# The stages' buffers moved beneath the weights and activations in on-chip memory

## The edit

The permanent tiles are allocated after the stages' buffers. Those open and close in scopes, so the addresses that they used would be free again, and one tile `stages` of 19,712 f32 in each partition, allocated first, holds their place. The order above it is `xT`, `w_hi`, `w_lo`, the raw weights, `resid`, `work` and the small tiles. In each partition the stages' buffers now begin at 0 bytes, `xT` at 78,848, `w_hi` at 95,232, `w_lo` at 128,000, the raw weights at 160,768, `resid` at 185,344, `work` at 193,536 and the small tiles at 201,728. Sizes, numbers of buffers, instructions and semaphores are unchanged; `sigb`, a view of `work`, is made later.

```diff
+ARENA = 19712
...
-        raw = [sbuf(f"w_raw{i}", [P, UNIT]) for i in range(RAW_SLOTS)]
-        w_hi = [sbuf(f"w_hi{i}", [P, UNIT], F32R) for i in range(SPLIT_SLOTS)]
-        w_lo = [sbuf(f"w_lo{i}", [P, UNIT], F32R) for i in range(SPLIT_SLOTS)]
-        resid = sbuf("resid", [P, NB, D])
-        work = sbuf("work", [P, NB, D])
-        xT_both = sbuf("xT", [P, 2, KD, S], F32R)
-        xT = [xT_both[:, 0], xT_both[:, 1]]
...
-                self.sigb = work[:, :, :].rearrange("p b d -> p (b d)").rearrange("p (t n) -> p t n", n=S)
...
             scope.close()
             if st == "x":
                 mem_scope.close()
+
+        sbuf("stages", [P, ARENA])
+        xT_both = sbuf("xT", [P, 2, KD, S], F32R)
+        xT = [xT_both[:, 0], xT_both[:, 1]]
+        w_hi = [sbuf(f"w_hi{i}", [P, UNIT], F32R) for i in range(SPLIT_SLOTS)]
+        w_lo = [sbuf(f"w_lo{i}", [P, UNIT], F32R) for i in range(SPLIT_SLOTS)]
+        raw = [sbuf(f"w_raw{i}", [P, UNIT]) for i in range(RAW_SLOTS)]
+        resid = sbuf("resid", [P, NB, D])
+        work = sbuf("work", [P, NB, D])
+        ident = sbuf("ident", [P, P])
...
+        at["d"].sigb = work[:, :, :].rearrange("p b d -> p (b d)").rearrange("p (t n) -> p t n", n=S)
```

More of the change, by code:

```diff
@@ L308, in build_program @@
                 mem_scope.close()
+        sbuf("stages", [P, ARENA])
[7 more added lines that the diff above has]
+        ident = sbuf("ident", [P, P])
+        minus_half = sbuf("minus_half", [P, 4])
+        gain_g = sbuf("gain_g", [P, D])
+        gain_b = sbuf("gain_b", [P, D])
+        stats = sbuf("stats", [P, NB, 32])
+        pre_names = ("ffn1_pre_g_2", "mem_g_2")
+        pre_gain = {name: sbuf(f"cols_{name}", [P, KD]) for name in pre_names}
+        at["d"].sigb = work[:, :, :].rearrange("p b d -> p (b d)").rearrange("p (t n) -> p t n", n=S)
         ext_dram = {k: nc.dram_tensor(f"ext_{k}", [h, REL], F32, kind="Internal").ap() for k, h in (("a0", A_H), ("a1", A_H), ("c", C_H))}
```

## What the kernel has to compute

```python
def swiglu(x, w_gate_up, w_down):
    g, u = jnp.split(x @ w_gate_up, 2, axis=-1)
    return (jax.nn.silu(g) * u) @ w_down

for i in range(DEPTH):                       # DEPTH = 4
    ...                                      # y = mixer of kind i % 3, over h
    h = layer_norm(DN_ALPHA * h + y, ln1_g[i], ln1_b[i])
    h = layer_norm(DN_ALPHA * h + swiglu(h, ffn_w_gate_up[i], ffn_w_down[i]), ln2_g[i], ln2_b[i])
```

## The kernel as it stood

| what | before |
|---|---|
| time, median of 3 runs | 1964.23 us (1964.18 to 1964.86) |
| profiled execution, its own time | 1965.97 us |
| its span | 1964.2 us |
| TensorE matmul busy | 1900.7 us, 97% |
| VectorE busy | 1264.1 us, 64% |
| ScalarE busy | 902.0 us, 46% |
| mean granted TensorE clock | 0.99 of full speed |
| read from device memory | 343.07 MB, 175 GB/s with the writes |

### Profiler output for the unedited kernel

How to read it: one execution, slowest core, us unless ns; L and a number is a source line. 1 busy time by engine, 2 the same in 40 slices (tenths; PEclk the granted TensorE clock), 3 DMA queues, 4 the chain that set the end, 5 groups by cost and what they waited for, 6 DMA issues and landing times.

```text
span 1964.2 us, 27258 instructions
## 1 busy us (share of the span) xinstructions
PE 1900.7 (97%) x11310; PEld 1644.9 (84%) x11310; DVE 1264.1 (64%) x1797; ACT 902.0 (46%) x1394; POOL 46.6 (2%) x66
## 2 busy tenths in 40 slices
PE   8999999979999998999999999999999999999998
PEld 5978887859888897988897988888888988888886
DVE  3666766646774677675655776577646867547763
ACT  3744443633443464443365444344436555445442
POOL 0000000000000000000000000000000001000000
PEclk9999999989999998999999999999999999999999
DMA  8636555534655733655563655466547345626651
GB/s 257 216 122 212 181 188 166 181 107 164 200 180 187 227 130 125 219 186 181 187 219 128 193 193 189 133 221 188 192 147 241 100 143 177 225 87 204 193 191 66
DMA packets 243840, 345.96 MB, mean 176 GB/s; under 512 B 9133, under 2 KB 207405, under 8 KB 243718
## 3 DMA queue, kind: packets, MB, share of 16 engines
q1 hardware_dynamic: 242704, 343.52, 53.5%
q10 hardware_dynamic: 918, 0.63, 0.1%
q0 software_dynamic: 96, 0.08, 0.0%
HBM read 343.07 MB, written 1.13 MB: 175 GB/s over the span
## 4 chain that ended last, share of the span: by engine, by line
PE 69%; DVE 6%; ACT 1%; issue 1%; POOL 1%; DVEq 0%; POOLq 0%; ACTq 0%
PE bank L423 28%; PE bank L536 15%; PE bank L404 12%; PE bank L534 9%; DVE w_lo L1306 2%; PE bank L533 2%; PE bank L437 1%; PE bank L627 1%; PE bank L592 1%; DVE xT L1311 0%; PE bank L581 0%; DVE stats L1367 0%; ACT w_hi L919 0%; PE bank L869 0%; PE bank L884 0%
## 5 line engine op out<-in xcount | busy, mean ns | idle before, releaser
L1306 DVE TENSOR_TENSOR w_lo<-w_raw,w_hi 128x1024 fp32r<-128x1024 f32 x610 | 718.3, 1220 | 386.4 <-ACT w_hi L919 386.3
L919 ACT ACTIVATE w_hi<-w_raw 128x1024 fp32r<-128x1024 f32 x610 | 610.7, 1051 | 535.6 <-PE bank L423 291.8
L536 PE MATMUL bank<-xT,w_hi 128*128 128x512 f32 x1512 | 538.8, 396 | 0.0
L534 PE MATMUL bank<-xT,w_lo 128*128 128x256 f32 x1728 | 446.4, 279 | 0.0
L534 PEld LDWEIGHTS bank<-xT,w_lo 128*128 128x128 f32 x1728 | 325.7, 188 | 18.7
L536 PEld LDWEIGHTS bank<-xT,w_hi 128*128 128x128 f32 x1512 | 283.7, 188 | 58.4
L423 PE MATMUL bank<-w_hi,xT 128*128 128x256 f32 (+2 forms) x1280 | 301.8, 327 | 8.3 <-DVE w_lo L1306 7.5
L404 PE MATMUL bank<-xT,w_hi 128*128 128x256 f32 x1536 | 287.0, 288 | 2.1 <-ACT b_silu_r L1123 2.1
L404 PEld LDWEIGHTS bank<-xT,w_hi 128*128 128x128 f32 x1536 | 242.1, 194 | 12.5 <-issue 6.8
L423 PEld LDWEIGHTS bank<-w_hi,xT 128*128 128x128 f32 x1280 | 217.1, 191 | 34.8 <-DVE w_lo L1306 7.4
L404 PE MATMUL bank<-xT,w_lo 128*128 128x256 f32 x768 | 218.9, 285 | 0.0
(11 more groups left out here) (288 smaller groups left out, 2016.3 us busy)
## 6 DMA issues: line engine op xcount, KB each, us to landing
w_raw<-ffn_w_gate_up SPq DMA_DIRECT2D x88, 1024.0 KB, 5.1
w_raw<-ffn_w SPq DMA_DIRECT2D x66, 1024.0 KB, 5.3
w_raw<-ffn_w_down SPq DMA_DIRECT2D x44, 1024.0 KB, 4.9
w_raw<-a_w_qkv SPq DMA_DIRECT2D x24, 1024.0 KB, 6.1
w_raw<-w_in SPq DMA_DIRECT2D x18, 1024.0 KB, 5.3
w_raw<-b_w_in SPq DMA_DIRECT2D x12, 1024.0 KB, 5.2
w_raw<-c_w_qkv SPq DMA_DIRECT2D x12, 1024.0 KB, 5.3
w_raw<-a_w_o SPq DMA_DIRECT2D x8, 1024.0 KB, 4.9
```

What stands on the lines that cost most here:

```text
L534: e.matmul(half(bk)[:, 0:S], w[1][:, t, cols], xT[0][:, t, :], start=False, stop=False)
L536: mm = e.matmul(half(bk), w[0][:, t, cols], xT_both[:, :, t, :], start=False, stop=t == tiles - 1)
L919: e.activation(w_hi[u % SPLIT_SLOTS][:, sl], raw[u % RAW_SLOTS][:, sl], ACT.Copy).then_inc(*w_hi_full.next((u, k)))
L1306: e.tensor_tensor(l, raw[u % RAW_SLOTS][:, sl], h.bitcast(F32), ALU.subtract).then_inc(*w_lo_full.next((u, k)))
```

## Expected

The prediction took TensorE to bound the kernel nearly everywhere, busy 97% of the span. Its sum was 1964.2 us plus 0, as it saw no price of place, so it named 1964.2 us, with a range from 1957 to 1972.

## On the chip

New time over old: 0.9935, so faster.

The kernel with the change takes 1951.26 us (1949.69 to 1954.33, 4 runs) against 1964.27 us before (1964.18 to 1964.86, 4 runs). The ratio is 0.9935, with a 95% interval of 0.9922 to 0.9947, so 13 us or 0.65% faster. The profiled execution took 1952.45 us, its span is 1950.7 us, 13.5 us shorter than before.

A forecast was written before the change was run, and what follows sets the result against it.

The forecast's parts named there:

- The question put: TensorE matmuls and weight loads: whether an operand's place in memory sets the pace; the prediction saw no price of place.
- the term: Price of operand place on TensorE, whole kernel: plus 0 us, its busy 1900.7 us staying.
- The other comparison: 512-column matmuls: 396 ns with `xT` moving (L536) against 398 or 397 ns with `w_hi` moving, read as one pace.
- The rival: TensorE operand reads collide with DMA, ScalarE or VectorE writes: 11310 pairs lose 1 ns each, 11.3 us, 1975.5 us; slower 0.20.

## Review

### Why the prediction was wrong

It named 1964.2 us, with 1957 to 1972, and the time is 1951.26 us, faster by more than the range allowed. It gave faster by over 0.2% a chance of 0.18, but named no mechanism for it.

**The main cause.** In the kernel before, the blocks of the feed-forward and cross-attention stages that are loaded as stationary operands began 96 bytes away, counted by 256, from the remainder of the weights that stream as the moving operand. The 512-column matmuls then started every 234 ns. The change makes both remainders equal, and they start every 227 ns. There are 1776 such matmuls (1584 in the feed-forward stages, 192 in the cross attention), and the distances between their starts sum to 13.1 us less. That was isolated: the order of before with an unused tile of 160 bytes beneath the stages' buffers took 1951.52 us, and the new order with the old remainder put back took 1964.34 us. Being beneath or above the weights has no price that these runs can resolve; the new order moved the start of the stages' buffers to another remainder by accident. That the remainders count by 256 bytes comes from one kernel with another remainder in each feed-forward stage: 0 and 256 bytes from the weights' gave 226.7 and 226.8 ns, and 32, 64 and 128 gave 232.4 to 233.3 ns.

**What was right.** The kernel is bound by TensorE, so only the pace of the matmuls could move the time; VectorE and ScalarE stayed within 0.1 us in busy time and no wait explains the gain. The question put, whether an operand's place sets the pace, was near: its place alone has no price that shows, its place against the other operand's has.

**The step that failed.** The prediction asked for a price of each operand's own place: 396 ns with `xT` moving, 398 or 397 ns with `w_hi` moving, loads of 188 to 191 ns from three places. It found none, put the term at nothing and kept TensorE's busy time at 1900.7 us; it went to 1888.4 us. The price hangs on the two operands together, and it lay in the two numbers that were read as one: 398 ns has `xT` stationary, at the weights' own remainder, and 397 ns has `f_hT_hi` stationary, 96 bytes off. The 398 ns mixes matmuls in a steady stream with others that waited (5.9 us of idle time before them, and maxima far above the median). In the kernel before, the view by tile of one opening of an attention stage (minimum, median, maximum in ns) has

```profile
L423 PE MATMUL bank<-w_hi,xT x27: 389/389/389, 975.8 to 984.6; 128*128 128x512 f32 x27
```

against a median of 397 ns with `f_hT_hi` stationary in the projection that ends some 15 us earlier. The contrast of 8 ns was in the trace and the mean hid it: the clean stream with `xT` stationary was already at the pace that the feed-forward projections have after the change. The other comparison, 396 ns with `xT` moving, was of another form: the weights are stationary there and the moving operand is two pieces of 256 columns. The change left the two remainders of that form equal, and its pace too (233.7 ns between starts before and after); it is no yardstick for a form with one piece of 512 columns.

**A second fault** lies in the addresses. They were summed from sizes, with a start at 0 and without the rounding to 32 bytes, so every remainder in that list is off by 128 or 144 bytes; the memory map of the built program has them. The differences nearly stand even so: by the list the weights lay at a remainder of 0 by 512 and the stages' buffers at 336 before, and both at 0 after. The relation could have been asked from it. The prediction compared places and not remainders.

**The rival** that the prediction gave as its strongest way to the other side, a collision of operand reads that hangs on two addresses, was close to the mechanism, but with the wrong sign and the wrong partner. It had the reads of TensorE collide with the writes of others, and took it for granted that the kernel before was the undisturbed one. The runs place it between TensorE's two operands. With the weights shifted to the feed-forward buffers' remainder, those matmuls came every 226.7 ns and the ones with `xT` stationary went from 227.6 to 233.5 ns. Such a shift also moves the addresses that ScalarE and VectorE write, but the traces rule these writes out: of the feed-forward distances, 199 before and 175 after lie where no instruction of ScalarE, VectorE or GpSimd and no DMA packet ran, and their means are 234.2 and 226.7 ns, as everywhere. What in the memory makes it so was not shown.

The Trainium skill, in "TensorE: Matmul & The Clock Gate", section "Step-by-step: what each phase is for", says that TensorE has two independent read ports and that loading the next weights takes no read bandwidth from the running matmul. These runs differ from that in a small way: the weight loads kept their 188 ns, but the matmuls beside them came every 227 or every 234 ns, by how the two addresses stand to each other. The measurement decides, though it does not show whether the loss is one of reading.

### What to carry to other kernels

When tiles move in the memory, take their addresses from the built program, and compare the remainder by 256 bytes of the stationary block with that of the moving operand, pair by pair; an unused tile of a few dozen floats can be worth as much as a new layout. Here it was 7 ns in 234, on matmuls of 512 columns with 512-byte stationary rows in f32, and it paid because TensorE was busy 97% of the span. Equal remainders are not the best for every form: with the weights stationary and `xT` moving in two pieces, 352 bytes apart was faster (231.7 ns) than equal (233.7 ns). Before a difference of some ns between forms is called none, compare medians of undisturbed stretches or distances between starts, not means over the whole span.

### What the runs showed of the hardware that had not been expected

- The pace of 512-column matmuls with the weights moving hangs on how far, by 256 bytes, the stationary block begins above the weights: 0 gives 226.7 ns, 128 gives 232.4 ns, 64 and 32 give 233.3 ns, and 96 gives 234.2 ns. The side counts too: with `d_oT` of the sparse attention stationary, 64 bytes beneath the weights in the changed kernel, the mean of 38 distances is 229.9 ns, and it is 229.7 and 229.3 ns in two other runs with that relation. Only 0 gave 227 ns; the order of the others is not explained. The pace does not hang on the absolute alignment: it is 227 ns at a remainder of 480 by 512 for both operands.
- The slow pace is no random loss. In the kernel before the distances of starts repeat with a period of seven, 231, 238, 237, 231, 234, 235, 234 ns, while in the steady stretches of the changed kernel they are 226 or 227 ns.
- With the weights stationary and `xT` moving, equal remainders are not the best: there the shift of the weights away from that of `xT` took 512-column matmuls from 233.7 to 231.7 ns (mean of the distances under 260 ns). Why this form wants another distance stays open.
